# Norms at the borders taken row tile by row tile, and the feed-forward up projection by 512-column matmuls

**Trace summary.** One profiled execution on the slowest core, in us unless ns is written; L12 is line 12 of the kernel. 1 busy time (PEld: TensorE's weight loads), 2 busy tenths in 40 slices (PEclk: granted clock), 3 DMA queues, 4 the chain that ended last, 5 costly groups with the idle time before them and its releaser, 6 DMA issues.

```text
span 1324.5 us, 19440 instructions
## 1 busy us (share of the span) xinstructions
PE 1265.7 (96%) x7834; PEld 1108.2 (84%) x7834; DVE 835.1 (63%) x1432; ACT 665.6 (50%) x1086; POOL 187.2 (14%) x228
## 2 busy tenths in 40 slices
PE   5999999998899999999889999999988999999998
PEld 4878888876799999777679999978977877899997
DVE  5486647764486666775547666676788456554443
ACT  5445445454365555665536555574863334543442
POOL 0073305440000000052200000011036000000000
PEclk9999999998799999999979999998999999999999
DMA  7643324322145555543224555465331225455551
GB/s 262 222 160 126 128 96 173 144 96 96 48 149 190 187 191 191 197 162 128 96 71 155 189 191 191 160 219 185 119 127 64 67 93 191 159 164 188 190 191 64
DMA packets 27977, 199.40 MB, mean 151 GB/s; under 512 B 3104, under 2 KB 3120, under 8 KB 4592
## 3 DMA queue, kind: packets, MB, share of 16 engines
q1 hardware_dynamic: 26928, 192.98, 40.8%
q0 software_dynamic: 816, 4.88, 1.0%
q10 hardware_dynamic: 144, 0.30, 0.1%
HBM read 195.53 MB, written 2.62 MB: 150 GB/s over the span
## 4 chain that ended last, share of the span: by engine, by line
PE 85%; DVE 7%; ACT 4%; POOL 2%; issue 1%; DMA 0%; DVEq 0%; ACTq 0%; POOLq 0%
PE ps L1915 31%; PE ps L1897 21%; PE ps L1930 19%; PE ps L2015 4%; PE ps L2116 2%; POOL small L1040 2%; DVE wl L1425 2%; PE ps L1966 2%; PE ps L2001 1%; ACT wh L1181 1%; PE ps L1950 1%; ACT XH L1196 1%; PE ps L1877 1%; PE ps L1989 1%; DVE arena L1682 1%
## 5 line engine op out<-in xcount | busy, mean ns | idle before, releaser
L1181 ACT ACTIVATE wh<-raw 128x1024 fp32r<-128x1024 f32 (+1 forms) x366 | 372.8, 1049 | 301.3 <-PE ps L1915 189.0
L1425 DVE TENSOR_TENSOR wl<-raw,wh 128x1024 fp32r<-128x1024 f32 (+1 forms) x366 | 439.7, 1228 | 99.7 <-ACT wh L1181 99.7
L1040 POOL TENSOR_TENSOR small<-small,keep 128x16 f32<-128x16 f32 (+2 forms) x36 | 80.5, 2235 | 889.6 <-DVE small L1438 537.2
L1915 PE MATMUL ps<-XH,wh 128*128 128x256 f32 x1152 | 189.0, 287 | 0.0
L1915 PE MATMUL ps<-XL,wh 128*128 128x256 f32 x1152 | 187.6, 286 | 0.0
L1915 PE MATMUL ps<-XH,wl 128*128 128x256 f32 x1152 | 187.0, 285 | 0.0
L1915 PEld LDWEIGHTS ps<-XH,wh 128*128 128x128 f32 x1152 | 162.8, 194 | 3.6 <-issue 1.5
L1915 PEld LDWEIGHTS ps<-XL,wh 128*128 128x128 f32 x1152 | 161.3, 195 | 0.0
L1915 PEld LDWEIGHTS ps<-XH,wl 128*128 128x128 f32 x1152 | 160.9, 194 | 0.0
L1897 PE MATMUL ps<-wh,XL 128*128 128x512 f32 (+1 forms) x496 | 150.0, 403 | 0.3 <-DVE XL L1453 0.3
L1897 PE MATMUL ps<-wh,XH 128*128 128x512 f32 (+1 forms) x496 | 139.3, 403 | 3.6 <-ACT wh L1181 3.5
(11 more groups left out here) (204 smaller groups left out, 1303.9 us busy)
## 6 DMA issues: line engine op xcount, KB each, us to landing
raw<-in_w SPq DMA_DIRECT2D x181, 1024.0 KB, 4.9
scr<-arena POOLq DMA_DIRECT2D x1, 1536.0 KB, 8.3
raw<-in_w SPq DMA_DIRECT2D x2, 528.0 KB, 3.7
x<-in_x SPq DMA_DIRECT2D x2, 512.0 KB, 5.2
arena<-scr POOLq DMA_DIRECT2D x1, 1024.0 KB, 7.2
out<-x SPq DMA_DIRECT2D x2, 512.0 KB, 2.6
arena<-in_a POOLq DMA_DIRECT2D x1, 992.0 KB, 5.4
arena<-in_c POOLq DMA_DIRECT2D x1, 908.0 KB, 5.2
```

The lines of the kernel that those rows point to most:

```text
L1040: return g.tensor_tensor(v, v, K.kt["mhalf"][:, 0:n], ALU.pow)
L1181: s.activation(K.wh[n % RING][:, o], K.raw[n % RAW][:, o], ACT.Copy).then_inc(S["hi"], 1)
L1425: v.tensor_tensor(K.wl[n % RING][:, o], K.raw[n % RAW][:, o], K.wh[n % RING][:, o].bitcast(F32), ALU.subtract).then_inc(S["lo"], 1)
L1915: e = pe.matmul(o, wt[:, j, cols], xa[:, 4 * si + j, :], start=i == 0 and si == 0 and nt % 2 == 0, stop=i == 11 and si == 1, skip_group_ch ...
```

**Starting point.**

| | before |
|---|---|
| median of 3 runs | 1329.93 us (1323.31 to 1330.44) |
| profiled execution, its own time | 1326.34 us |
| its span | 1324.5 us |
| mean granted TensorE clock | 0.976 |
| PE busy | 1265.7 us, 96% |
| PE weight loads | 1108.2 us, 84% |
| DVE (VectorE) busy | 835.1 us, 63% |
| ACT (ScalarE) busy | 665.6 us, 50% |
| POOL (GpSimd) busy | 187.2 us, 14% |
| PE in the chain of waits | 85% |
| HBM | 150 GB/s over the span |

**Task.**

```python
x = x + mixer(rmsnorm(x, attn_norm[i]))
h = rmsnorm(x, ffn_norm[i])
u = h @ w_up
uc = conv_b + sum(conv_w[j] * up[:, j:j + S] for j in range(3))   # up is u, padded by 2 rows
gate, val = uc[..., :D_FF], uc[..., D_FF:]
x = x + (silu(gate) * val) @ w_down
...
# third layer: x + (silu(h2 @ w_gate) * (h2 @ w_up)) @ w_down
```

**Modification.**

- `norm` goes, and with it the opening's order: `first_norm` opens the first mixer, and the loads of the weights stand between those of x.
- `border` runs the last two `wide` slots of each part by quarters: both slots' passes for row tile 0 first, then those for tile 1, with the residual and norm of tile 0 placed among the latter. The last border (m = 6) has the residuals alone.
- The feed-forward's unit 0 goes by `tok` for rows, is copied, transposed and copied again. Units 1 to 10 go by `pair`: 512-column matmuls of the high weight part over the high and the low part of x side by side, then 256-column ones of the low weight part over the high part of x. ScalarE copies the second half out (`up_add`), and VectorE adds the first half to it. The convolution then reads SBUF.
- Units 9 and 10 follow each other without a `wide` between.
- Some waits of the last head group and of the third mixer's scalars change in number of steps.

```diff
         for i in range(13):
             if i < 11:
                 g = r(256 * i, 256 * i + 256)
-                if isinstance(up, tuple):
+                two = up if isinstance(up, tuple) else (up, up)
+                if i == 0 and isinstance(up, tuple):
                     for k in (0, 4):
                         out.append((up, layer, list(range(k, k + 4)), g))
+                elif i == 0:
+                    unit(up, layer, cat(g + off_gate, g + off_val))
                 else:
-                    unit(up, layer, cat(g + off_gate, g + off_val))
-            if i > 1:
-                out.append((down, layer, [2 * i - 4, 2 * i - 3], r(0, D)))
+                    out.extend((nm, layer, list(range(8)), g + off) for nm, off in zip(two, (off_gate, off_val)))
+            for d in range(7, 11) if i == 12 else range(i - 2, i - 1) if 1 < i < 9 else ():
+                out.append((down, layer, [2 * d, 2 * d + 1], r(0, D)))
 
     def qk(name, ng, hg):
...
@@ -287,35 +288,31 @@
             self.hurry()
         return n
 
-    def norm(self, between=lambda: None, split=False):
+    def first_norm(self):
 
         m = self.norms
         self.norms += 1
         for hf in range(2):
-            self.add("residual", m, 0, hf)
             self.add("square", m, 0, hf)
         self.add("root", m, 0)
-        self.add("residual", m, 1, 0)
-        self.add("square", m, 1, 0)
         self.add("scale", m, 0, 0)
-        self.add("residual", m, 1, 1)
-        self.add("high", m, 0, 0)
-        self.add("high", m, 0, 1)
-        self.add("square", m, 1, 1)
         self.add("scale", m, 0, 1)
+        self.hurry()
+        self.hurry()
+        for ci in range(4):
+            self.add("high", m, 0, ci)
         self.add("low", m, 0, 0)
         self.add("low", m, 0, 1)
+        self.hurry()
+        self.add("low", m, 0, 2)
+        self.add("low", m, 0, 3)
+        for _ in range(3):
+            self.hurry()
+        for hf in range(2):
+            self.add("square", m, 1, hf)
         self.add("root", m, 1)
-        self.add("high", m, 0, 2)
-        self.add("high", m, 0, 3)
         self.add("scale", m, 1, 0)
         self.add("scale", m, 1, 1)
-        between()
-        self.add("low", m, 0, 2)
-        self.add("low", m, 0, 3)
-        if not split:
-            self.second_tile(m, 0)
-            self.second_tile(m, 2)
 
     def second_tile(self, m, ci):
         self.add("high", m, 1, ci)
@@ -329,16 +326,79 @@
         self.units.append((self.slot, banks, m))
         ns = [self.next_slot(), self.next_slot()]
         self.crossed.add(ns[0])
-        for si, tt in ((0, 0), (1, 0), (0, 1), (1, 1)):
+        self.add("tok", u, 0, 0, 0)
+        self.add("tok", u, 0, 0, 1)
+        self.add("tok", u, 1, 0, 0)
+        self.second_tile(m, 0)
+        self.add("tok", u, 1, 0, 1)
+        self.second_tile(m, 2)
+        for si in range(2):
             for half in range(2):
-                self.add("tok", u, si, tt, half)
-                if tt == 1 and half == 1:
+                self.add("tok", u, si, 1, half)
+                if half == 1:
                     self.split(ns[si] + RING)
-                if tt == 1:
-                    self.pump()
-            if tt == 0:
-                self.second_tile(m, 2 * si)
+                self.pump()
         return u
+
+    def prepare(self):
+        if self.late:
+            self.hurry()
+
+    def border(self, ka, ca, kb, cb, ready=lambda: None):
+
+
+        m = self.norms
+        self.norms += 1
+        more = m < 6
+        na = self.next_slot()
+        self.crossed.add(na)
+        self.ends.append(na)
+
+        def quarter(n, tt, hf):
+            self.add("wide", n, tt, hf, *((ka, self.at[ca]) if n == na else (kb, self.at[cb])), False, n != na, "x")
+        for hf in range(2):
+            quarter(na, 0, hf)
+            self.pump()
+        ready()
+        nb = self.next_slot()
+        for hf in range(2):
+            quarter(nb, 0, hf)
+            self.pump(hf == 0)
+            self.add("residual", m, 0, hf)
+            if more:
+                self.add("square", m, 0, hf)
+        if more:
+            self.add("root", m, 0)
+            self.add("scale", m, 0, 0)
+            self.add("scale", m, 0, 1)
+        quarter(na, 1, 0)
+        quarter(na, 1, 1)
+        self.split(na + RING)
+        self.prepare()
+        quarter(nb, 1, 0)
+        self.add("residual", m, 1, 0)
+        if more:
+            for ci in range(4):
+                self.add("high", m, 0, ci)
+                if ci < 2:
+                    self.add("low", m, 0, ci)
+                if ci == 1:
+                    self.add("square", m, 1, 0)
+        quarter(nb, 1, 1)
+        self.split(nb + RING)
+        self.add("residual", m, 1, 1)
+        if more:
+            self.add("square", m, 1, 1)
+            self.add("low", m, 0, 2)
+            self.add("low", m, 0, 3)
+            self.add("root", m, 1)
+            self.prepare()
+            self.add("scale", m, 1, 0)
+            self.add("scale", m, 1, 1)
+
+    def summed(self, m, q):
+
+        return 4 * self.ends[m - 1] + (3, 4, 7, 8)[q]
 
...
                     self.pump()
         return u
 
+    def paired(self, f, i):
+
+        u = len(self.units)
+        self.units.append((self.slot, (4, 5, 6, 7), f.m))
+        for n in range(4):
+            if n % 2 == 0:
+                slot = self.next_slot()
+            self.add("pair", f, u, i, n, 0)
+            self.pump()
+            self.add("pair", f, u, i, n, 1)
+            if n % 2:
+                self.split(slot + RING)
+                self.add("up_add", f, i, n // 2)
+            self.pump()
+        return u
+
     def wide(self, kbase, chunk, first, last, emptied):
         n = self.next_slot()
-        if last and emptied == "x":
-            self.ends.append(n)
         for tt in range(2):
             for hf in range(2):
                 self.add("wide", n, tt, hf, kbase, chunk, first, last, emptied)
                 if tt == 1 and hf == 1:
                     self.split(n + RING)
-                self.pump(not last or 2 * tt + hf < PREP)
+                self.pump(not last or not tt + hf)
 
     def attention(self, a, hg, ready, values, finish):
...
             def go():
                 self.add("qk_sum", a, n)
                 yield
-                yield
+                if hg < 3:
+                    yield
                 self.add("qk_rope", a, n, u, early, 0)
                 if not early:
...
-        for i in range(4):
+        for i in range(2):
             self.until((a.name, i))
-            self.wide(2 * i, self.at[a.name, i], i == 0, i == 3, "x")
+            self.wide(2 * i, self.at[a.name, i], i == 0, False, "x")
+        self.until((a.name, 2))
+        self.border(4, (a.name, 2), 6, (a.name, 3), lambda: self.until((a.name, 3)))
         self.drain()
 
     def ffn(self, f, m):
-        self.norm()
-
         def rows(i):
             for part in range(5 if f.conv else 4):
@@ -490,22 +566,38 @@
                     self.over.add((f.name, i))
                 yield
 
-        for i in range(13):
-            if i < 11:
-                f.units[i] = self.unit(m, (4 + 2 * (i % 2), 5 + 2 * (i % 2)), True)
-                f.chunks[i] = self.chunk((f.name, i))
-                g = rows(i)
-                next(g)
-                self.hiq.append(g)
-            if i > 1:
-                d = i - 2
-                self.until((f.name, d))
-                self.wide((2 * d) % 8, f.chunks[d], d == 0, d == 10, "x")
-                f.freed[d] = self.slot
+        def turned_rows():
+            self.add("up_copy", f, 1)
+            yield
+            self.add("up_turn", f)
+            for h in range(2):
+                self.add("up_add", f, 0, h)
+            yield from rows(0)
+
+        f.units[0] = self.first_unit(m, (0, 1))
+        self.add("up_copy", f, 0)
+        f.chunks[0] = self.chunk((f.name, 0))
+        self.hiq.append(turned_rows())
+        def down(d):
+            self.until((f.name, d))
+            self.wide((2 * d) % 8, f.chunks[d], d == 0, False, "x")
+            f.freed[d] = self.slot
+
+        for i in range(1, 11):
+            f.units[i] = self.paired(f, i)
+            f.chunks[i] = self.chunk((f.name, i))
+            g = rows(i)
+            next(g)
+            self.hiq.append(g)
+            if 1 < i < 9:
+                down(i - 2)
+        down(7)
+        down(8)
+        self.until((f.name, 9))
+        self.border(2, (f.name, 9), 4, (f.name, 10), lambda: self.until((f.name, 10)))
 
     def third(self, c, m):
         a = c.band
-        self.norm(split=True)
         pair, silu, out = [0], [], self.over
 
...
             self.add("sc4", c)
-            yield
-            yield
+            for _ in range(5):
+                yield
             self.add("sc5", c, self.pt("kT"))
...
         for j in range(2):
             self.add("m_turn", c, j, self.pt(("m", j)), ks[j])
```

(128 more changed lines are left out.)

8 lines of the change are left out of this document (4 added, 4 removed).

**After the run.** Change in run time: -1.0%.

The changed kernel takes 1312.87 us (median of 4 runs, 1311.68 to 1314.68) beside 1328.05 us (4 runs, 1323.31 to 1330.44) of the kernel before. The ratio is 0.9895, 95% interval [0.9866, 0.9925]: some 15 us faster, where 41 were forecast, and outside the forecast range.

A forecast was written before the change was run, and what follows sets the result against it. The prediction took TensorE, 96% busy, as the bound. 1329.9 - 10 (matmul overhead) - 28 (borders) - 3 (opening) - 3 (head-group tail and third mixer) gave about 1286, stated as 1289 us, range 1273 to 1308.

The forecast's parts named there:

- the new timing of the last head group: Tail of the last head groups: a gain of 3 us, counted together with the longer delay in the third mixer.
- the borders: Between parts, tile 0's norm runs under tile 1's quarter passes: five borders of some 48 us give 28 us.
- The pairs: Feed-forward units: 64 matmuls instead of 96, some 12 ns saved per matmul, 12 us over 30 units.
- the first units: Three first feed-forward units: 8 more transposes each, giving back about 2 us, net 10 us with the matmul saving.
- The third mixer: Longer delay in the third mixer: a gain, within 3 us shared with the tail of the last head groups.
- The opening: Kernel start, 23.9 us: weights loaded between the halves of x, a gain of 3 us.
- the additions: VectorE, two additions per feed-forward unit, about 0.7 us each: they fit in the 17 us period without becoming the bound.
- The strongest way to be slower: Feed-forward: additions queue behind weight splits, banks come late, 30 units stall 2 us each: 1346 us; chance of slower 0.06.

**Why the forecast direction was right and its size wrong.**

Two steps of the forecast failed: the new timing of the last head group was booked as a gain, and the borders were priced at twice their worth. The main cause of the gap between 15 us and the forecast 41 is that timing, in the first two mixers: one empty step in place of two between the request for the inverse roots of q and k and their use, and three in place of five ahead of the transposes. It was booked as a gain (3 us, together with the longer delay in the third mixer) and costs 12 to 14. With the old timing put back and all the rest of the change kept, the kernel took 1297.9 us, 0.979 of the kernel before, and the span fell by 12.4 us; with the one step alone put back it took 1302.2. With the new timing alone in the kernel before, it took 1350.9 us against 1325.9.

The mechanism can be read in VectorE's timeline of the changed kernel, in the first mixer's last head group (start us, us, instruction, idle before and its releaser). L1594 makes the request for the inverse roots, L1610 multiplies by them, L1614 belongs to the rotation, L1542 splits weights, L1663 scales a finished head, and L1137 is GpSimd's power:

```profile
269.57 0.17 DVE L1594 TENSOR_SCALAR small<-small 128x16 f32<-128x16 f32 x1
269.66 1.22 DVE L1542 TENSOR_TENSOR wl<-raw,wh 128x1024 fp32r<-128x1024 f32 x1
270.79 0.16 DVE L1653 RECIPROCAL small<-small 128x1 f32<-128x1 f32 x1
273.67 0.69 DVE L1610 TENSOR_TENSOR arena<-ps,small 128x512 f32<-128x512 f32 x1 [2.72 <-POOL small L1137]
274.40 0.82 DVE L1614 TENSOR_TENSOR arena<-arena 128x256 f32<-128x256 f32 x2
275.14 1.27 DVE L1542 TENSOR_TENSOR wl<-raw,wh 128x1024 fp32r<-128x1024 f32 x1
276.33 0.21 DVE L1663 TENSOR_TENSOR arena<-ps,small 128x64 f32<-128x64 f32 x1
```

In the kernel before, the scaling (L1546 there) stood ahead of the multiply (L1493):

```profile
269.07 0.17 DVE L1477 TENSOR_SCALAR small<-small 128x16 f32<-128x16 f32 x1
...
271.60 0.23 DVE L1546 TENSOR_TENSOR arena<-ps,small 128x64 f32<-128x64 f32 x1
273.17 0.69 DVE L1493 TENSOR_TENSOR arena<-ps,small 128x512 f32<-128x512 f32 x1 [1.34 <-POOL small L1040]
```

TensorE in the same stretch of the changed kernel (L2125 are the attention's transposes, L2021 a unit's matmuls):

```profile
269.01 1.63 PE L2021 MATMUL ps<-wh,XX 128*128 128x512 f32 x6
...
272.54 0.49 PE L2125 MATMUL ps<-keep,arena 128*128 128x128 f32 x3
276.60 0.60 PE L2125 MATMUL ps<-keep,arena 128*128 128x128 f32 x3 [3.57 <-DVE arena L1663]
276.90 2.87 PE L2021 MATMUL ps<-wh,XX 128*128 128x512 f32 x6
```

VectorE asks GpSimd for the inverse roots at 269.57, and GpSimd's power takes 3.82 us. With a step dropped, the multiply that needs them (L1610) is the next but two in VectorE's order. VectorE stands for 2.72 us, then does the multiply, 0.82 us of rotation and a weight split of 1.27 us, and only then the 0.2 us scaling of a finished head (L1663). Until this has read its bank, TensorE's next transposes must not overwrite it: 3.57 us of idle TensorE. In the kernel before, VectorE waited 1.34 us for the same power, but with the scaling already done, and TensorE had no such wait. And the six 512-column matmuls behind the 3.57 us take 2.87 us where six took 1.63 a few us before: the granted clock is 0.56 from 276.6 to 279.6 us, near the lower of its two levels (1.2 and 2.4 GHz), after 1.00 from 264.4 to 276.6. With the power replaced by a multiplication of 1.13 us, which leaves the normalisation of q and k out, the same order waits 0.87 us here and the kernel takes 1299.8 us. The step looked like slack because it holds no work; it hid the latency of another engine.

The Trainium skill, "TensorE: Matmul & The Clock Gate", Part 1 ("The HAM clock gate"), says that a clock gate sets TensorE's clock by how busy the engine has been recently. For 512 columns at the lower level the Trainium skill gives 427 ns in the same part, and the trace agrees: in the chain of waits the six take 2.57 us, 428 ns each.

**The pairs, right.** The forecast was 12 us from 32 matmuls fewer in each of 30 units, at 12 ns each, and 2 back for the first units. The period fell from 16.98 to 16.61 us, and with the 512-column matmuls split in two the span rose by 10.6 us, the median by 12.4, and the period was 16.98 again. What the first units give back was not measured on its own. The Trainium skill, "TensorE: Matmul & The Clock Gate", section "Back-to-back issue gap", gives 2.5 ns beyond the columns for a warm isolated matmul, which would make the saving 32 x 2.5 x 30 = 2.4 us, an estimate from that page. The chain of waits before, where each matmul has its own f32 weight load, shows 12 ns (228 ns for 512 columns, 120 for 256), and the measurement decides.

**The borders, right in kind, about twice too large.** The forecast booked 48 us of border time before and 28 us of gain. The step that failed was to take stretches of 9.7, 14.2, 5.8 and 11.4 us as border time, less only 5.5 us of unit matmuls in the second. Three of them also held output matmuls: the one from 533.2 us holds 5.3 us of `wide`, the one from 1120.7 us as much, the one from 340.4 us 3.5. The time from the last output matmul to the first unit matmul, transposes included, was 6.0, 2.2, 5.6, 2.1 and 5.9 us, 22 in all: a gain of 28 was not there to be had. In the changed kernel nothing is left between the two but the eight transposes, 0.8 us at each border, now among the output's matmuls. With the borders slot by slot again and the first units still by rows, the time between is 2.8 or 2.9 us at each, and the kernel takes 1327.6 us, 15.9 more by spans. By these times the row-tile order is worth about 2 us at each border, 10 in all. In that run 12.6 of the 15.9 us are lost by the end of the first border, and the end of the first mixer ahead of it has a granted clock of 0.77 (293 to 352 us), where the changed kernel has 0.93 (288.8 to 338.7); how much of the loss is the clock's stays open.

**The third mixer, wrong sign.** It starts 9.7 us earlier and ends 6.3 us earlier. Its attention needs a bias table that goes out to memory and comes back. GpSimd's timeline of the changed kernel:

```profile
887.24 0.61 POOL L1184 DMA_DIRECT2D scr<-arena  x1 [8.12 <-ACT arena L1394]
...
899.71 0.96 POOL L1188 DMA_DIRECT2D arena<-scr  x1 [6.15 <-DMA scr<-arena]
```

The way out starts 9.7 us earlier than before (896.90), but takes 12.2 us in place of 8.3, and the way back 9.6 in place of 7.2. So the table is back at 909.3 us where it was back at 915.3 (908.09 and 7.2), 6 us earlier and not 9.7, and the mixer ends 6.3 us earlier. The first scores (from 899.81; before, from 914.50) now come ahead of the table, and TensorE waits 7.42 us at 911.22 where it waited for no table before. Both transfers stand in full in the changed kernel's chain of waits, and neither in that of the kernel before. This is read from the two traces; no run isolates it, nor the longer delay of this mixer's scalars.

**The opening and the additions, right.** The opening gave 3.9 us for 3 forecast. The strongest way to be slower, late banks behind the additions, did not come: the period stays 16.61 or 16.62 us in all five steady periods that were read.

By spans: 3.9 + 10.6 + 15.9 - 12.4 - 3.4 = 14.6 of the 14.7 us. That it comes out so closely is luck: the terms were measured each beside the rest of the change, the spans of one kernel differ by several us, and what the first units by rows gain ahead of the three feed-forwards (2.8 or 2.9 us of border in place of 5.6 to 6.0) and cost in matmuls stands in no term. With the old timing the 1297.9 us would have lain inside the forecast range, though the borders were still priced too high.

**What to carry to other kernels.**

Before an empty step between a request to another engine and its use is dropped, read how long that engine takes and what stands behind the use in the order of the engine that will wait: a 0.2 us instruction that frees a bank can hold TensorE for 3.6 us. Price a border from the last matmul of one part to the first of the next, in TensorE's timeline, not from a stretch that still holds matmuls of either. When a stage starts earlier, look for its longest chain that no engine's speed shortens, by the traces here a table's way through memory, since the gain can end there.

**What the runs showed of the hardware that was not expected.**

- Waits can cost more than themselves. The same 11.8 us of additional waits went with 12.4 us of span in the changed kernel and 26.8 in the kernel before, whose two tail stretches fell to clocks of 0.87 and 0.77 from 1.00 and 0.88. Behind the first of these waits, 1.97 us in both, the granted clock stayed at 1.00 in the changed kernel (251 to 256 us) and was 0.56 in the kernel before with the new timing (256 to 263 us).
- Executions of one kernel differ, and the clock with them. With the dropped step alone put back, spans of 1294.0, 1297.5, 1303.3 and 1307.6 us went with mean clocks of 0.992, 0.986, 0.982 and 0.977.
- GpSimd's power over 16 columns took 3.82 us, over 1 column 0.55 to 0.9; a multiplication over 16 columns in its place took 1.13.
- A 1.5 MB transfer to memory took 12.2 us where it had taken 8.3. All transfers together moved 299 GB/s meanwhile, and 307 before; 2.1 MB of weights went beside it, and 1.0 MB before.
